# Value weights in parts of 512, 256 and 264 columns, and another order of the first two value tiles

### What is the reference?

```python
h = rmsnorm(x, norm_mix_g[l])
z = jnp.einsum('bsd,de->bse', h, w_in[l])
...
v = z[..., o2:o3].reshape(B, S, N_ATTN_HEADS, HEAD_DIM)
log_f = jax.nn.log_sigmoid(z[..., o3:o4].astype(jnp.float32) + b_f[l].astype(jnp.float32))
```

### Which lines change?

The three value weight tensors get 512, 256 and 264 columns, that is 4, 2 and 2 heads. In tiles 0 and 1 the 512-column part runs first, on four banks, in steps of four chunks for each bank; then come the 264- and 256-column parts, which together with it take all eight banks. In tile 0 those also go in steps of four chunks; in tile 1 each group runs its 16 chunks through. Banks 6 and 7 are now also used for values, so the sums of squares wait for them, and they for the sums. All four quarters of x for tile 0 are asked for at once, where two of them waited for value weights, and x for tile 1 waits for an earlier weight quarter. ScalarE squares x of tile 1 after all twelve values of tile 0 are out of their banks, where four of the eight squares stood in the middle of them. From tile 2 on the order stays (264, then the other two), with the new widths.

```diff
-VW = (384, 384, 256 + NH)
+VW = (512, 256, 256 + NH)
+V_HEADS = ((0, 4), (4, 2), (6, 2))
...
+    first_banks = ({0: (0, 1, 2, 3), 2: (4, 5, 6, 7), 1: (0, 1, 2, 3)}, {0: (4, 5, 0, 1), 2: (2, 3, 6, 7), 1: (4, 5, 0, 1)})
+
+    def pieces_of(kind, oi):
+        return (0, 2, 1) if kind == "v" and oi <= 1 else part_pieces[kind]
...
             e.dma_start(out=g1col[:], in_=g1col_d[:]).then_inc(s_first, 16)
-            load_xq(0, 0)
-            load_xq(0, 1)
+            for i in range(4):
+                load_xq(0, i)
             e.dma_start(out=bfb[:], in_=bf_d[0:1, :].partition_broadcast(128)).then_inc(s_bf, 16)
-            e.wait_ge(s_wv[0][0], 16)
-            load_xq(0, 2)
-            e.wait_ge(s_wv[0][1], 16)
-            load_xq(0, 3)
-            e.wait_ge(s_wv[1][2], 16)
+            e.wait_ge(s_wv[2][2], 16)
             for i in range(4):
                 load_xq(1, i)
...
+                if oi in (1, 2):
+                    e.wait_ge(s_evA, use_cnt[use_no["v", oi - 1, 2, 3]])
+                    e.wait_ge(s_fe, 4 * oi)
...
+            def value_groups(oi, parts, c0, c1):
+
+                for pi, b in parts:
+                    n = use_no["v", oi, pi, b]
+                    bank = use_bank[n]
+                    if oi == 0 and b == 0:
+                        e.wait_ge(s_wv[pi][c0 // 4], 16)
+                    if c0 == 0:
+                        bank_free(n)
+                        if bank == PS_F:
+                            e.wait_ge(s_xcl, oi + 1)
+                        if bank == PS_ST:
+                            e.wait_ge(s_xl, oi + 1)
+                    for c in range(c0, c1):
+                        if pi == 0 and b == 0:
+                            e.wait_ge(s_hT, 16 * oi + c + 1)
+                        ins = e.matmul(ps[bank][:, 0:VW[pi]], lhsT=hT[oi][:, c, b * 128:(b + 1) * 128], rhs=Wv[pi][:, c, :],
                                        start=(c == 0), stop=(c == KC - 1))
-                        if c == KC - 1:
-                            ins.then_inc(s_mm, 1)
+                    if c1 == KC:
+                        ins.then_inc(s_mm, 1)
+
+            def first_values(oi):
+                wide, narrow = [(0, b) for b in range(4)], [(pi, b) for pi in (2, 1) for b in range(4)]
+                for i in range(4):
+                    if oi == 0 and i == 3:
+                        x_sum(0)
+                    value_groups(oi, wide, 4 * i, 4 * i + 4)
+                if oi == 0:
+                    for i in range(4):
+                        value_groups(oi, narrow, 4 * i, 4 * i + 4)
+                else:
+                    value_groups(oi, narrow[:2], 0, KC)
+                    x_sum(oi)
+                    value_groups(oi, narrow[2:], 0, KC)
...
                     k = 0
-                    for pi in part_pieces[kind]:
+                    for pi in pieces_of(kind, oi):
                         for b in range(4):
-                            if oi == 0 and k == 6:
-                                for pr in range(4):
-                                    x_square(1, pr)
                             value_from_bank(oi, pi, b)
                             if kind == "v" and oi >= 2 and 2 <= k < 10:
                                 x_square(oi + 1, k - 2)
                             k += 1
+                    if oi == 0:
+                        for pr in range(8):
+                            x_square(1, pr)
                     if kind != "f":
                         store_v(oi)
                     if oi == 0:
-                        for pr in range(4, 8):
-                            x_square(1, pr)
                         x_rsqrt(1)
...
-            for pi, i in [(pi, i) for i in range(4) for pi in (2, 0)] + [(1, i) for i in range(4)]:
+            for pi, i in [(0, i) for i in range(4)] + [(pi, i) for i in range(4) for pi in (2, 1)]:
```

More of the change, by code:

```diff
@@ L353, in build, with then_use @@
     turn = [0]
-    def then_use(kind, t, pi, b, banks):
+    def then_use(kind, t, pi, b, banks, bank=None):
         by = "D" if kind in "kq" else "A"
@@ L358, in then_use @@
         n_by[by] += 1
-        bank = banks[turn[0] % len(banks)]
-        turn[0] += 1
+        if bank is None:
+            bank = banks[turn[0] % len(banks)]
+            turn[0] += 1
         use_no[kind, t, pi, b] = n
@@ L374, in build @@
     part_pieces = {"v": (2, 0, 1), "f": (2,), "w": (0, 1), "k": (0, 1)}
+    first_banks = ({0: (0, 1, 2, 3), 2: (4, 5, 6, 7), 1: (0, 1, 2, 3)}, {0: (4, 5, 0, 1), 2: (2, 3, 6, 7), 1: (4, 5, 0, 1)})
+    def pieces_of(kind, oi):
+        return (0, 2, 1) if kind == "v" and oi <= 1 else part_pieces[kind]
     f_no = {}
+    turn[0] = 2
     for kind, oi in kv_parts:
-        for pi in part_pieces[kind]:
+        for pi in pieces_of(kind, oi):
             for b in range(4):
-                then_use("k" if kind == "k" else "v", oi, pi, b, (0, 1, 2, 3, 4, 5))
+                then_use("k" if kind == "k" else "v", oi, pi, b, (0, 1, 2, 3, 4, 5), first_banks[oi][pi][b] if kind == "v" and oi <= 1 else None)
                 if kind != "k" and pi == 2:
@@ L779, in values @@
                 ins.then_inc(s_mm, 1)
[L781 to L796, removed]
-                                       start=(c == 0), stop=(c == KC - 1))
-                        if c == KC - 1:
-                            ins.then_inc(s_mm, 1)
+            def value_groups(oi, parts, c0, c1):
[14 more added lines that the diff above has]
+                        ins = e.matmul(ps[bank][:, 0:VW[pi]], lhsT=hT[oi][:, c, b * 128:(b + 1) * 128], rhs=Wv[pi][:, c, :],
+                                       start=(c == 0), stop=(c == KC - 1))
+                    if c1 == KC:
+                        ins.then_inc(s_mm, 1)
@@ L956, in _ @@
                 elif oi <= 1:
-                    first_values(oi, 0)
-                    first_values(oi, 1)
+                    first_values(oi)
                 else:
@@ L1163, in value_from_bank @@
                 n = use_no["v", oi, pi, b]
-                heads = 3 if pi < 2 else 2
+                h0, heads = V_HEADS[pi]
                 e.wait_ge(s_mm, n + 1)
@@ L1167, in value_from_bank @@
                     e.wait_ge(s_xc, oi + 1)
-                e.activation(out=(vst0 if oi == 0 else vst)[:, 3 * pi:3 * pi + heads, b, :], in_=ps[use_bank[n]][:, 0:heads * 128].rearrange("p (h d) -> p h d", d=128),
+                e.activation(out=(vst0 if oi == 0 else vst)[:, h0:h0 + heads, b, :], in_=ps[use_bank[n]][:, 0:heads * 128].rearrange("p (h d) -> p h d", d=128),
                              func=AF.Copy, scale=Rcol[:, oi, b:b + 1] if oi < NCH else 1.0).then_inc(s_evA, 1)
```

### What did one profiled run look like?

One profiled execution on the slowest core, in us unless ns is written; L12 is line 12 of the kernel. 1 busy time (PEld: TensorE's weight loads), 2 busy tenths in 40 slices (PEclk: granted clock), 3 DMA queues, 4 the chain that ended last, 5 costly groups with the idle time before them and its releaser, 6 DMA issues.

```text
span 3201.4 us, 46408 instructions; the slowest of 8 cores (3192.3 to 3201.4 us)
## 1 busy us (share of the span) xinstructions
PE 3108.3 (97%) x15183; PEld 1475.5 (46%) x15183; DVE 1423.5 (44%) x2284; ACT 889.9 (28%) x1413; POOL 940.0 (29%) x963
## 2 busy tenths in 40 slices
PE   6999999999999999999999999998999999999996
PEld 4555555444444444444444444443444444444442
DVE  4313233663446365656656565436232233223226
ACT  3232213662232244343444434121101100100012
POOL 1242311221003356556555665142200000000005
PEclk9999999999999999999999999999999999999998
DMA  9576537662135555455445544635644444344446
GB/s 199 145 164 152 138 77 119 136 125 66 40 104 186 129 102 103 98 104 101 112 104 97 104 96 81 144 106 184 163 79 75 79 79 76 73 76 79 79 76 174
DMA packets 94280, 354.43 MB, mean 111 GB/s; under 512 B 9952, under 2 KB 32608, under 8 KB 63072
## 3 DMA queue, kind: packets, MB, share of 16 engines
q0 software_dynamic: 26304, 167.82, 30.6%
q1 hardware_dynamic: 47808, 163.71, 17.7%
q10 hardware_dynamic: 19936, 19.92, 1.8%
HBM read 475.12 MB, written 52.49 MB: 165 GB/s over the span
## 4 chain that ended last, share of the span: by engine, by line
PE 92%; DMA 4%; DVE 2%; issue 1%; ACT 1%; POOL 0%; SPq 0%; DVEq 0%; ACTq 0%; POOLq 0%
PE ps L1083 27%; PE ps L1101 27%; PE ps L809 12%; PE ps L777 5%; PE ps L888 4%; PE ps L818 3%; PE ps L993 3%; PE ps L876 3%; PE ps L995 3%; PE ps L796 1%; DMA Vs<-vst 1%; DVE X L1737 1%; DMA wring<-w_out_b 1%; PE ps L896 1%; DMA Wv<-w_v 1%
## 5 line engine op out<-in xcount | busy, mean ns | idle before, releaser
L1083 PE MATMUL ps<-h2T,wring 128*128 128x512 bf16 x4096 | 926.2, 379 | 2.8 <-DVE h2T L1705 1.6
L1101 PE MATMUL ps<-aT,wringb 128*128 128x512 bf16 x4096 | 923.1, 379 | 2.6 <-DVE X L1760 2.0
L1083 PEld LDWEIGHTS ps<-h2T,wring 128*128 128x128 bf16 x4096 | 400.5, 98 | 479.5 <-issue 8.0
L1101 PEld LDWEIGHTS ps<-aT,wringb 128*128 128x128 bf16 x4096 | 399.7, 98 | 478.4 <-issue 6.0
L1900 POOL TENSOR_TENSOR accm<-accm,Pm 128x512 f32<-128x512 f32 (+3 forms) x416 | 435.8, 1048 | 208.7 <-ACT Pm L1265 185.5
L1760 DVE TENSOR_TENSOR X<-X,ps 128x512 f32<-128x512 f32 x512 | 344.6, 684 | 323.0 <-PE ps L1101 322.7
L809 PE MATMUL ps<-hT,W 128*128 128x512 bf16 x2048 | 479.4, 379 | 0.1
L1265 ACT ACTIVATE Pm<-Tm,NEGF 128x512 bf16<-128x512 f32 x448 | 302.6, 676 | 498.7 <-DVE Tm L1509 268.2
L1509 DVE SCALAR_TENSOR_TENSOR Tm<-ps,Fm 128x512 f32<-128x512 f32 x448 | 283.2, 632 | 296.6 <-PE ps L876 259.9
L1375 ACT ACTIVATE aT<-ps 128x512 bf16<-128x512 f32 x256 | 152.2, 595 | 852.2 <-DVE ps L1755 851.7
L1755 DVE SCALAR_TENSOR_TENSOR ps<-ps,R 128x512 f32<-128x512 f32 x256 | 178.7, 698 | 444.1 <-PE ps L1083 442.7
(11 more groups left out here) (165 smaller groups left out, 2141.9 us busy)
## 6 DMA issues: line engine op xcount, KB each, us to landing
wringb<-w_ff POOLq DMA_DIRECT2D x68, 1024.0 KB, 8.7
wring<-w_ff POOLq DMA_DIRECT2D x64, 1024.0 KB, 8.9
wring<-w_out_b SPq DMA_DIRECT2D x26, 1024.0 KB, 5.9
xq<-x_ext SPq DMA_DIRECT2D x16, 1024.0 KB, 12.5
xq<-x_own SPq DMA_DIRECT2D x16, 1024.0 KB, 8.8
X<-x_own SPq DMA_DIRECT2D x16, 1024.0 KB, 11.8
out<-X SPq DMA_DIRECT2D x16, 1024.0 KB, 4.4
KVm<-KTs SPq DMA_DIRECT2D x56, 256.0 KB, 4.5
```

What stands on the lines that cost most here:

```text
L1083: ins = e.matmul(ps[PS_FF[m_f1(p, fg, n) % 3]][:], lhsT=wring[slot_of[piece]][:, c, j * 128:(j + 1) * 128], rhs=h2T[hf][:, c, :], start=(i ...
L1101: ins = e.matmul(ps[PS_FF[m % 3]][:], lhsT=wring2[slot_of[piece]][:, c, j * 128:(j + 1) * 128], rhs=aT[:, hf, c, :], start=(c == 0), stop= ...
```

### What were the times without the change?

| | before |
|---|---|
| median of 3 runs | 3271.36 us |
| lowest and highest run | 3211.98, 3320.12 us |
| the profiled execution's own time | 3202.96 us |
| its span on the slowest core | 3201.4 us |
| spans of the 8 cores | 3192.3 to 3201.4 us |
| TensorE busy (matmul) | 3108.3 us, 97% |
| VectorE busy | 1423.5 us, 44% |
| ScalarE busy | 889.9 us, 28% |
| TensorE's share of the chain that ended last | 92% |
| TensorE's mean granted clock | 0.991 to 0.993 by core |

### What did the forecast say?

The prediction took TensorE as the bound, waiting first for weights, then x, in the first 98 us. Tile 0 ending at about 57 us and tile 1's 28, 2 and 4 us gained about 7 us: 3264 us, range 3200 to 3300.

### Faster or slower?

About level: a run takes 0.38% less time than it did.

| | before | after |
|---|---|---|
| median of 7 runs | 3246.35 us | 3202.76 us |
| lowest run | 3209.98 us | 3194.69 us |
| ratio after to before | | 0.9962, 95% interval 0.9944 to 0.9979 |
| profiled execution's own time | 3202.96 us | 3202.76 us |
| spans of the 8 cores in it | 3192.3 to 3201.4 us | 3182.0 to 3201.2 us |

The ratio is the number to go by: it leaves out executions in which a die ran at a lower granted clock, as do the ratios and timed runs further down, and those are inside the medians. It says 0.38% faster, 12 us, with an interval of 7 to 18 us.

What follows compares the result with a forecast made beforehand.

Steps and rivals of the forecast that it cites:

- When x arrives: Start of tile 0: the last x quarter, asked for at once, lands near 31 us, not 34.9.
- Tile 0: to end at about 57 us: Values of tile 0 on TensorE: wide part ends at 43 us, narrow columns add 14, ending about 57, not 65.
- estimated 12 us: Tile 0 after the last x quarter: squares, their sum and the last wide quarter together take 12 us.
- The narrow part: End of tile 0: 520 narrow columns cost 14 us at the rate of later value tiles.
- Tile 1: 28 us of matmuls, 2 of sums, 4 of starving, 34 in all: Values of tile 1: matmuls, sums, and a new wait of about 4 us as wide quarters starve for x.
- The sum: 7 us: Total gain ahead of the keys: they start near 91 us in place of 98.4, about 7 us or 0.2%.
- Where it acts: The first 98 us, before the keys; a microsecond won there is one at the end; later tiles gain nothing.
- Slower matmuls: Tiles 0 and 1: 384-column matmuls changing bank every time take 175 ns, against 163 at the later tiles' rate.
- The strongest way to slower: Start: x shares transfer engines with larger first weights; first matmul 5 us later, tile 1 starves 15, end 3281 us.
- The predicted time of 3264 us: Whole kernel: 3264 us, range 3200 to 3300; chance 0.95 of staying within 2%.

### Why the prediction came out too small

The main cause of the measured outcome: the values of tiles 0 and 1 are finished 10.8 us earlier (keys of tile 0 start at 87.1 us and not 97.9, mean of the 8 cores), and the timed ratio of 0.9962, 12 us with an interval of 7 to 18, agrees. Two parts of the change make most of it, together. The x quarters of tile 0 are asked for at once, so the scaling of the last starts at 27.7 us and not 34.7. And the sum of squares of tile 1 no longer stands ahead of its last quarter of chunks, so the time won in tile 0 survives tile 1. With the x requests alone put back, 5.5 of the 10.8 us were lost; with the place of the sum alone put back, 8.5 were lost. The kernel before with the early x alone gained nothing (keys at 99.2 us). The two losses add up to more than the gain because each part needs the other.

Point by point, beginning with the step that failed:

- **When x arrives.** The prediction had the last x quarter of tile 0 at "near 31" us and gave no working for it. It came at 27.7 us as a mean of the cores, 28.2 on core 5, from which the prediction was made. This is the term that was mis-sized. Rows of the kernel before held a nearer number: its first two quarters were scaled at 9.2 and 14.9 us, 5.7 us apart, and only the third had to wait, until 29.7. Carried on at that pace the last comes at about 26 us (an estimate), and in the kernel before with x asked for at once it did come at 25.4; after the change the quarters came at 8.9, 15.4, 22.2 and 28.2.
- **Tile 0: to end at about 57 us.** The direction was right and the size too small: on core 5 it ended at 55.3 us, as a mean of the cores at 53.8, and it was 65.2 and 64.6 before. The "estimated 12 us" from x to the end of the wide part was near: as a mean the sum ended at 35.2 us and the last wide quarter takes 3.5 us more at full clock, so the wide part ended near 39. Before, on core 5, the sum of squares took 3.5 us from its start to the next matmul, and the granted clock was 0.71 in 32 to 40 us and 0.64 in 40 to 48, around waits of 4.3 and 3.9 us. After, with waits of 2.1 and 1.2 us there, the sum took 1.9 us and the clock was 0.79 and then 1.00; on core 0 it was 1.00 in both stretches. The narrow part took the 14 to 15 us that were forecast.
- **Tile 1: 28 us of matmuls, 2 of sums, 4 of starving, 34 in all.** On core 5, 32.2 us, so with 1.8 us for the sum the starving was 2.5 us and not 4. As a mean tile 1 took 33.3 us with 3.6 us of starving: 1.7 us of it stand as waits for scaled x in the rows, the rest is short waits between matmuls and, on core 7, a granted clock of 0.79 in 68 to 72 us and 0.78 in 72 to 76, after a wait of 2.7 us.
- **The sum: 7 us.** Measured 10.8 at the mark. On core 5 the keys were forecast at 91 us and started at 87.5: 1.7 us of the 3.5 stem from tile 0 and 1.8 from tile 1. As a mean of the cores tile 0 gave 10.8 us where 8 were forecast, and tile 1 took as long as before where 1 us more was forecast.
- **Where it acts.** The prediction put the whole effect ahead of the keys of tile 0 and none into later value tiles. Right: a later value tile takes 28.0 us in both kernels. The Trainium skill's "TensorE: Matmul & The Clock Gate" (Wait — 56ns, not 53.3ns?) gives a matmul at the high clock its columns over 2.4 GHz and 2.5 ns more; an estimate by that rule has 192 matmuls with 66,048 columns take 28.0 us whatever the widths. The trace agrees there; it does not for the 384-column matmuls of tiles 0 and 1 in the kernel before, which took 174 ns where the rule gives an estimate of 162.5.
- **What the prediction did not see.** It booked tile 1 as a cost only. The last x quarter of tile 1 is scaled at 64.6 us before and 65.4 after: it did not come earlier. What changed is the work behind it. The squares of that quarter take VectorE until 73 to 74 us. In the old order the sum had to come before the last quarter of the first half, because its six banks can't be emptied without the root and the second half needs the same six. In the new order four wide and two narrow groups fit into banks that the sum does not use, so TensorE has work until the adds are done. With the sum put back TensorE stood 5.3 us on core 5, and its granted clock was 0.68 from 68 to 76 us, where the changed kernel had 1.00. So 34 us for tile 1 came out near the measured time although the prediction never asked what holds tile 1 once tile 0 is early: in the old order with the early x, tile 1 took 44 us on core 5.
- **Slower matmuls.** The prediction named 175 ns for 384 columns where the bank changes every time, against 163. With the old order and only the four-chunk steps, the last 120 matmuls of tile 1 took 18.7 us on core 5 where they took 20.4, and the keys started 3.1 us early. That the old order of 384-column matmuls cost 11 to 13 ns each is shown; that the bank is the reason is not, since in the kernel before with the new widths alone, banks alternating as before, 91 matmuls took 13.3 us where 217 ns for 512 columns makes 13.1.
- **The strongest way to slower.** It had all of x crowd out the first weights. In the old order with x asked for at once the first matmul did come at 21.4 us and not 18.0, and TensorE starved in tile 1. In the changed kernel it did not happen: the first matmul came at 16.2 us, and at 15.6 with the x requests put back. It needs one weight quarter of 512 columns and not two that make 648, which fits, but no run took this apart. The Trainium skill's "DMA: Bandwidth & Descriptors" (Queues, rings and completion order) has each transfer engine take turns between the queues that have work; the later first weights of that run (21.4 us and not 18.0) agree.
- **The predicted time of 3264 us** was 61 us over the median measured, and three of the seven runs of the changed kernel (3194.7 to 3198.5 us) lay under the lower end of the range, 3200. Its 7 us were taken off 3271.36, a median of three runs that differed by 108 us; the size of the change could not be read off that number, only off a ratio.

What stays open. In the profiled pair 6.5 of the 10.8 us were given back after the keys had started. Waits for keys, values and queries in attention rose from 1.1 us a core to 3.9 (5.3 and 3.5 us on core 0, 0.9 on core 6), which is 2.8 of the 6.5; the rest was not traced. Asking for two competing loads later brought those waits from 3.9 to 1.6 us a core. But waits of this size also came and went between pairs of cores in other kernels, and the timed runs show no such loss, so it is not shown that the change causes them. Nor was any run made of the changed kernel with the old widths or the old chunk-by-chunk order, so what these two parts are worth in it is not known; in the kernel before they moved the mark by 1.7 and 3.1 us, each in one profile.

### What carries over to other kernels?

An input that arrives earlier is worth only what the next wait lets through: here x 9.3 us earlier gave nothing in the old order (keys at 99.2 us and not 97.9), until the reduction that waits for the next tile's squares was moved behind work that doesn't need it. Before moving a reduction back, count the banks: it can wait for as long as there are free banks for groups whose results need no root yet. For a change of a few us in thousands, take a mark in the trace on every core, learn how far it moves between two profiles of the same code (1.4 us here), and go by a ratio and not by a difference of medians.

### What did the runs show of the hardware?

A 384-column bf16 matmul took 174 ns where six banks alternate at every matmul, and 163 ns where one bank takes the group; with the banks changed every four matmuls the extra was gone, at a granted clock of 1.00. With 512 and 256 columns on six alternating banks there was no such extra: 91 matmuls in 13.3 us, where 217 ns for 512 columns makes 13.1. TensorE left idle for 5.3 us in the middle of its work had a granted clock of 0.68 in the 8 us around it, and of 0.90 in the next 8, and the keys of that core started 6.2 us later than in the changed kernel (93.7 against 87.5). Left idle for 7.0 us on another core, it had 0.50 (1.2 GHz) in 72 to 80 us, and the keys started 11.0 us later (96.9 against 85.9). And a 1 MB store issued beside broadcast loads took 26.6 to 32.6 us to land, differing by core in one execution.
